# Four layer openings: the third weight lot's low part on GpSimd, its high part between two halves on ScalarE

## What was changed

A list `POOL_LO` names the third lot (k = 2) of the four stages that `half_tail` opens. For these four lots:

- GpSimd makes the low part, with the same subtraction of 128x1024 that DVE made, each behind `hi_ready` of its lot; the four stand at the head of GpSimd's list, ahead of the 24 tiles of the attention. It signals a semaphore of its own, `pool_lo`; `lo_ready` gives that for these lots and counts `weights_lo` without them.
- ACT makes the high part between the last tile of half 0 and the first of half 1, no longer behind half 1.
- DVE leaves the lot out; at the end of `half_tail` it makes the fourth lot's low part alone.

```diff
+POOL_LO = [("down", 2), ("ffi201", 2), ("ffi210", 2), ("qkv", 2)]
...
         def lo_ready(tag, k):
-            return sem("weights_lo"), SPLIT_AT[tag, k] + 1
+            if (tag, k) in POOL_LO:
+                return sem("pool_lo"), POOL_LO.index((tag, k)) + 1
+            i = SPLIT_AT[tag, k]
+            return sem("weights_lo"), i + 1 - sum(SPLIT_AT[lot] < i for lot in POOL_LO)
...
             pool.memset(XP[:, :, 0:CONV - 1], 0.0).then_inc(*mark("conv_pad", 0))
+            for tag, k in POOL_LO:
+                pool.wait_ge(*hi_ready(tag, k))
+                i = split_slot(tag, k)
+                pool.tensor_tensor(wlo[:, i, :], wring[:, raw_slot(tag, k), :], whi[:, i, :].bitcast(F32),
+                                   ALU.subtract).then_inc(sem("pool_lo"), 1)
...
                 half_hi(norm, 0, range(KT - 1, KT), l, n3)
+                split_ahead(tag, lots_[1])
                 half_hi(norm, 1, range(KT), l, n3)
-                for k in lots_[1:]:
-                    split_ahead(tag, k)
+                split_ahead(tag, lots_[2])
...
                 half_norm(norm, 1, l, n3)
-                for k in lots_[1:]:
-                    split_ahead(tag, k)
+                split_ahead(tag, lots_[2])
```

## What the kernel has to compute

```python
for layer in range(2):
    # mx, mc: nine vectors of length 1024 each for x and for ctx, from mod_w
    x  = x  + 0.5 * mx[2] * swiglu_2(modulate(rms_norm_2(x,  g[layer, 0]), mx[0], mx[1]), ffn_in[layer, 0], ffn_out[layer, 0])
    xc = xc + 0.5 * mc[2] * swiglu_2(modulate(rms_norm_2(xc, g[layer, 0]), mc[0], mc[1]), ffn_in[layer, 0], ffn_out[layer, 0])
    hx = modulate(rms_norm_2(x, g[layer, 1]), mx[3], mx[4]);  hc = the same of xc
    ox, oc = mla_mixer(hx, hc) if layer == 0 else swa_mixer(hx, hc)
    x = x + mx[5] * ox                       # and xc in layer 0
    x = x + 0.5 * mx[8] * swiglu_2(modulate(rms_norm_2(x, g[layer, 2]), mx[6], mx[7]), ffn_in[layer, 1], ffn_out[layer, 1])
return rms_norm_2(x, final_g)
```

## Baseline

| | |
|---|---|
| median of 3 runs | 2622.36 us (2615.62 to 2624.57) |
| the profiled execution | 2620.26 us, of which its span is 2618.4 us |
| PE busy | 2578.4 us, 98% of the span |
| DVE busy | 1725.2 us, 66% |
| ACT busy | 1160.2 us, 44% |
| GpSimd busy | 39.1 us, 1% |
| mean granted TensorE clock | 0.997 |

### Profiler output for the unedited kernel

One profiled execution on the slowest core, in us unless ns is written; L12 is line 12 of the kernel. 1 busy time (PEld: TensorE's weight loads), 2 busy tenths in 40 slices (PEclk: granted clock), 3 DMA queues, 4 the chain that ended last, 5 costly groups with the idle time before them and its releaser, 6 DMA issues.

```text
span 2618.4 us, 37370 instructions
## 1 busy us (share of the span) xinstructions
PE 2578.4 (98%) x14982; PEld 2227.8 (85%) x14982; DVE 1725.2 (66%) x2857; ACT 1160.2 (44%) x1831; POOL 39.1 (1%) x29
## 2 busy tenths in 40 slices
PE   8999999999999999999999999999999999999998
PEld 7999988999998898888887788888888888887887
DVE  6656888765678885677665565556665445576875
ACT  6565555546556552222244542222242222356553
POOL 0000000000000000000000000000000000014000
PEclk9999999999999999999999999999999999999999
DMA  5543577644456664555533024445534445342664
GB/s 192 182 153 128 178 222 218 195 137 153 138 193 202 212 191 145 161 193 179 159 127 101 1 81 149 146 145 156 165 117 145 145 142 176 125 126 65 193 207 140
DMA packets 116860, 404.56 MB, mean 155 GB/s; under 512 B 13264, under 2 KB 18512, under 8 KB 116560
## 3 DMA queue, kind: packets, MB, share of 16 engines
q1 hardware_dynamic: 116688, 402.17, 48.5%
HBM read 399.10 MB, written 1.05 MB: 153 GB/s over the span
## 4 chain that ended last, share of the span: by engine, by line
PE 91%; DVE 5%; ACT 2%; issue 1%; DMA 0%; SPq 0%; DVEq 0%; ACTq 0%
PE psum L645 21%; PE psum L647 21%; PE psum L646 21%; PE psum L651 13%; PE psum L652 6%; PE psum L1087 3%; DVE wlo L1818 1%; ACT whi L1344 1%; DVE arena L1874 1%; DVE HLO L1879 1%; PE psum L1179 1%; PE psum L1151 1%; DMA wring<-w_proj 0%; ACT HHI L1364 0%; PE psum L1169 0%
## 5 line engine op out<-in xcount | busy, mean ns | idle before, releaser
L1818 DVE TENSOR_TENSOR wlo<-wring,whi 128x1024 fp32r<-128x1024 f32 x599 | 725.6, 1223 | 307.6 <-ACT whi L1344 304.7
L1344 ACT ACTIVATE whi<-wring 128x1024 fp32r<-128x1024 f32 x599 | 622.1, 1053 | 397.9 <-PE psum L647 329.7
L645 PE MATMUL psum<-HHI,whi 128*128 128x512 f32 (+1 forms) x1448 | 532.4, 368 | 6.8 <-DVE wlo L1818 3.4
L646 PE MATMUL psum<-HLO,whi 128*128 128x512 f32 (+1 forms) x1448 | 526.5, 364 | 0.0
L647 PE MATMUL psum<-HHI,wlo 128*128 128x512 f32 (+1 forms) x1448 | 526.3, 363 | 0.0
L645 PEld LDWEIGHTS psum<-HHI,whi 128*128 128x128 f32 x1448 | 273.0, 189 | 55.2 <-DVE HLO L1879 5.8
L646 PEld LDWEIGHTS psum<-HLO,whi 128*128 128x128 f32 x1448 | 273.2, 189 | 42.7
L647 PEld LDWEIGHTS psum<-HHI,wlo 128*128 128x128 f32 x1448 | 273.1, 189 | 42.2
L645 PE MATMUL psum<-H,whi 128*128 128x256 f32 x1024 | 298.4, 291 | 8.2 <-DVE wlo L1818 4.3
L646 PE MATMUL psum<-H,whi 128*128 128x256 f32 x1024 | 290.8, 284 | 0.0
L647 PE MATMUL psum<-H,wlo 128*128 128x256 f32 x1024 | 290.7, 284 | 0.0
(11 more groups left out here) (354 smaller groups left out, 3974.2 us busy)
## 6 DMA issues: line engine op xcount, KB each, us to landing
wring<-ffn_in SPq DMA_DIRECT2D x264, 512.0 KB, 4.2
wring<-mod_w SPq DMA_DIRECT2D x144, 512.0 KB, 4.2
wring<-ffn_out SPq DMA_DIRECT2D x96, 448.0 KB, 4.0
wring<-w_proj SPq DMA_DIRECT2D x66, 512.0 KB, 3.8
wring<-w_gate SPq DMA_DIRECT2D x64, 512.0 KB, 4.1
wring<-ffn_out SPq DMA_DIRECT2D x48, 512.0 KB, 3.8
wring<-w_up SPq DMA_DIRECT2D x20, 512.0 KB, 3.5
wring<-w_out SPq DMA_DIRECT2D x16, 512.0 KB, 3.6
```

The lines of the kernel that those rows point to most:

```text
L645: mm(out_, w[0], a[0], start=start, stop=False)
L646: mm(out_, w[0], a[1], start=False, stop=False)
L1344: A(whi[:, i % SLOTS, :], wring[:, raw_slot(tag, k), :], ACT.Copy).then_inc(sem("weights_hi"), 1)
L1818: TTN(wlo[:, i, :], wring[:, raw_slot(tag, k), :], whi[:, i, :].bitcast(F32), ALU.subtract).then_inc(sem("weights_lo"), 1)
```

## Measured

About level: a run takes 0.28% more time than it did.

The changed kernel takes 2628.72 us (median of 15 runs, 2622.71 to 2635.02), the kernel before 2621.42 (15 runs beside it, 2615.62 to 2625.69): 1.0028 times as long, 95% interval 1.0022 to 1.0035, that is +7.3 us (+5.8 to +9.2). The profiled execution takes 2628.71 us, its span 2626.9 against 2618.4 before, at a mean granted TensorE clock of 0.995 against 0.997. The forecast was 2626.0; the time lies in its range, 2.7 us above it, and the change is slower by a little under 0.3%.

The account below looks back on a forecast made before the run. PE bounds the kernel, paced by DVE through half 1. Per opening, 1.8 us of DVE lateness less 0.8 us of wait saved gives +1.0, four times +4 us: 2626 us on the median, range 2621 to 2630.

Parts of the forecast that it names:

- What bounds the kernel: Whole kernel: PE works 98% of the span; in half 1 DVE paces it, so any DVE delay reaches PE.
- Part 1: PE before the third lot at four openings: the 0.82 us wait goes, saving 3.3 us; fourth lot in time.
- Part 2: ACT between the halves: the moved rounding of 1.04 us fits an idle 0.95 us and costs nothing.
- Part 3: GpSimd at the openings: its subtraction takes 3.1 to 6.2 us, in time for PE 7.3 us later.
- Part 4: DVE at half 1's start: GpSimd's reads hold it 2.2 us, r 1.8 us late; net +4 us over four openings.
- (b): DVE at the openings: held for GpSimd's whole instruction, +7.6 to +20 us, 2630 to 2642; chance 0.20.
- The +4.7 of that passage: DVE at the openings: blocked for the skill's whole 2.25 us instruction, 2.0 us late, sum +4.7 us.
- (a): DVE at the openings: not held, or hardly, so the full gain of 3.3 us comes, 2619; chance 0.20.
- (c): GpSimd at the openings: DVE keeps it from reading until half 1 is over, +2 to +18 us; chance 0.08.

Follow-up runs that it names:

- GpSimd writing only: The changed kernel with GpSimd's four subtractions replaced by zero fills that read nothing from SBUF; 2618.77 us, ratio 0.9988 to the kernel before.
- the high part early, DVE as before: The kernel before with only ACT's rounding of the third lot moved between the halves, DVE subtracting as it did; 2620.35 us, ratio 0.9993.
- GpSimd's part alone: The changed kernel with ACT rounding the third lot behind half 1, as before the change, GpSimd subtracting from there; 2630.20 us, ratio 1.0032.

## Afterwards

### Why the prediction held, and the term it lacked

- **What bounds the kernel: right.** PE waited for DVE at both places, and what held DVE in half 1 reached PE in full: r 1.83 us later, PE 1.82.
- **Part 1, the gain: right.** The wait of 0.82 us is gone at all four openings, and the fourth lot is in time. Where nothing else is disturbed it is worth -3.1 us (GpSimd writing only), against -3.3.
- **Part 2, ACT: right.** Rounding in ACT's pause, the next tile without a wait. That it also makes DVE's subtractions earlier, worth 2.2 us by itself in the openings of the trace (the high part early, DVE as before), I had not seen: the gap of 0.82 was mostly DVE's wait for ACT.
- **Part 3, GpSimd in time: right, the length too high.** 2.49 us against an estimate of 3.1 to 6.2 by the scaling of 512 numbers; two inputs of 1024 take less than one (2.91). Where DVE is idle as it begins it takes 2.35 to 2.36 (GpSimd's part alone); here an s that DVE had begun ran on for 0.28 us beside it, and the 0.13 us more fit a short wait for that s. The estimate of 2.25 from the Trainium skill ("GPSIMD Engine Reference", Elementwise — side-by-side cycle accounting) was nearer, 10% low. SP's load went out sooner, as expected, at 1558.92.
- **Part 4, the hold: right in size, in part by luck.** 1.8 us late was the forecast, 1.83 the row; +4 us the sum, +4.0 the openings at full clock. Two errors of 0.2 us cancel in that: the hold ended 2.49 us behind GpSimd's start where the forecast had 2.25, and r was over 0.28 us behind the hold where the forecast gave it its full 0.49. The hold by numbers read fits all the rows: nothing read, nothing held; 512 numbers 0.55 us; 1024 numbers 1.16 us; 2048 numbers 2.49, here to the end of the instruction. That is a fit, not shown: the instructions differ in more than the numbers. The lock of whole instructions, rival (b)'s mechanism, fits the two-input subtraction equally well and fails for one input (1.16 of 2.91). For this change the two gave nearly the same number, since the instruction was as short as its reads; (b)'s 2630 to 2642 rested on the lengths of part 3, which were too high. That lock is also the Trainium skill's rule as I read it ("SBUF — State Buffer", SBUF: two separate sides). The traces agree with it for two inputs (r over 0.28 us behind the end of 2.49) and not for one. The +4.7 of that passage does not follow from the start used in the sum: 2.25 us from 1554.1 on makes DVE 1.9 us late, not 2.0, and the sum +4.2.
- **The term that lacked: the clock.** The sum took PE's lost time to be the gap. The step that failed is the sentence that ends part 4, "Per opening: 1.8 - 0.8 = +1.0 us; four times". It had PE standing still for over 2 us in one piece, which no opening of before had (0.48 and 0.66 us), and charged only the standing. The profile after charges 4.4 us more, in products at the level of 1.2 GHz; filling the gap takes 4.4 us away by the ratios, and cutting the hold into parts does much the same without filling. So +4 was little more than half of the +7.3 measured, and the time lies in the forecast's own range, 2621 to 2630, because that left room for scatter.
- **The rivals.** (a) falls: DVE is held. (c) falls: GpSimd's subtraction ran at once, four times 2.49 us, 0.13 more than where DVE is idle as it begins; in pieces, each side waited for the other. (b) is told above.

The clock's term could have been read before the change. Behind `qkv` PE has two waits of about that length in one piece in the kernel before, and the granted clock falls behind both (PE's timeline, then the stretches):

```profile
2350.96 0.70 PE L1240 MATMUL psum<-arena 64*128 64x256 f32 x4 [2.17 <-DVE HLO L2449]
...
2422.97 0.47 PE L651 MATMUL psum<-HHI,whi 128*128 128x512 f32 x1 [2.69 <-DVE HHI L1959]
```

```profile
2352.00:2354.00 2.00, 2.00 (x11) 0.98 (x12) 0.92 (x3) 0.66 (x3) 1.45 (x1) 0.54 0.55 213
...
2424.00:2426.00 2.00, 2.00 (x7) 1.63 (x6) 2.00 (x7) 1.39 (x3) 0.00 (x0) 0.50 0.00 0
```

What stays open: why the clock did not fall at the second opening of the changed kernel, behind the same 2.30 us, and why the fall at the third was twice as long. The length of the gap alone does not settle it: in the kernel before the clock was also down, to a mean of 0.59, from 27 to 31 us, behind a wait of 1.13 us. Nor was it tried what of the gain another order of s and r around GpSimd's subtraction would have kept.

### What to carry to other kernels

Before work goes to an idle engine, ask what both engines read at that moment: here GpSimd's subtraction took 1.82 us from the engine that it was to relieve, and that engine does the same work in 1.2. Price a stall of PE by its longest unbroken piece as well as by its sum: behind 2.3 us in one piece the products ran at half clock in three openings of four, behind nearly the same loss in parts of 0.8 us or less they did not. Look in the trace at hand for waits of that length and at the clock behind them. And look who is late behind whom: rounding early on ACT and starting PE on half a lot gave the whole gain with no new engine.

### What the runs showed of the hardware

- At the openings the granted clock fell to 0.50 in or just behind three of four gaps of 2.30 us and two of four of 1.84 (these ahead of the third lot), and behind none of 1.35, 0.99 or 0.76 us. In the kernel before it fell behind PE's two waits of 2.17 and 2.69 us behind `qkv`.
- GpSimd reading one input of 1024 float32 numbers takes 2.91 us and holds DVE, by its rows, for the first 1.16 of them; reading two takes 2.49 and holds it to the end; writing 1024 without reading takes 0.96 and holds nothing. The held instructions are of two SBUF inputs.
- Where both have instructions of this kind ready they alternate, one each, and GpSimd is slowed as well: 3.49 us for four pieces, 2.49 in one.
